# First mixer: rounded part and rest of the tokens moved through one weight load as one 2x256 product

**Profiler page.** One profiled execution on the slowest core, in us unless ns is written; L12 is line 12 of the kernel. 1 busy time (PEld: TensorE's weight loads), 2 busy tenths in 40 slices (PEclk: granted clock), 3 DMA queues, 4 the chain that ended last, 5 costly groups with the idle time before them and its releaser, 6 DMA issues.

```text
span 2080.1 us, 27383 instructions
## 1 busy us (share of the span) xinstructions
PE 2042.3 (98%) x10878; PEld 1742.7 (84%) x10878; DVE 1754.4 (84%) x2191; ACT 1402.5 (67%) x1740; POOL 56.5 (3%) x80
## 2 busy tenths in 40 slices
PE   9999999999999999999999999999999999999997
PEld 8889999988888777888897888888888888888886
DVE  4786878779998877778779899988999999999898
ACT  4567455557777656444647777877778777787774
POOL 0000000000000000000000000000000000000000
PEclk9999999999999999999999999999999999999999
DMA  8754786569999944687626999999999999999994
GB/s 345 309 224 164 302 321 245 203 260 390 382 381 379 355 168 163 262 335 269 265 80 267 375 375 386 364 383 373 380 390 370 385 367 390 382 378 375 389 395 188
DMA packets 57546, 661.31 MB, mean 318 GB/s; under 512 B 6592, under 2 KB 7488, under 8 KB 16064
## 3 DMA queue, kind: packets, MB, share of 16 engines
q1 hardware_dynamic: 45232, 594.69, 73.4%
q0 software_dynamic: 10528, 58.73, 7.5%
q10 hardware_dynamic: 1648, 6.03, 0.7%
HBM read 647.89 MB, written 11.54 MB: 317 GB/s over the span
## 4 chain that ended last, share of the span: by engine, by line
PE 69%; DVE 14%; DMA 12%; ACT 3%; issue 2%; SPq 0%; DVEq 0%; ACTq 0%
PE psum L2857 42%; PE psum L2588 15%; DVE stage_lo L2225 9%; DMA ring<-moe_w_down_in 7%; PE psum L2571 3%; DMA ring<-w_in 3%; DMA ring<-moe_w_up_in 1%; ACT stage_hi L1608 1%; PE psum L2550 1%; DMA ring<-w_in_in 1%; PE psum L3060 1%; PE psum L2506 1%; DVE h_lo L2439 1%; DMA ring<-moe_w_gate_in 1%; DVE ring_split L1893 1%
## 5 line engine op out<-in xcount | busy, mean ns | idle before, releaser
L2225 DVE TENSOR_TENSOR stage_lo<-ring,stage_hi 128x1024 fp32r<-128x1024 f32 (+1 forms) x934 | 1091.0, 1214 | 101.1 <-ACT stage_hi L1608 93.4
L1608 ACT ACTIVATE stage_hi<-ring 128x1024 fp32r<-128x1024 f32 (+1 forms) x934 | 943.8, 1051 | 291.3 <-PE psum L2857 100.2
L2857 PE MATMUL psum<-stage_hi,x_hi 128*128 128x512 f32 (+1 forms) x1344 | 528.9, 394 | 1.7 <-DVE stage_lo L2225 1.7
L2857 PE MATMUL psum<-stage_hi,x_lo 128*128 128x512 f32 (+1 forms) x1344 | 521.1, 388 | 0.0
L2857 PE MATMUL psum<-stage_lo,x_hi 128*128 128x512 f32 (+1 forms) x1344 | 519.9, 387 | 0.0
L2857 PEld LDWEIGHTS psum<-stage_hi,x_lo 128*128 128x128 f32 x1344 | 252.3, 188 | 53.1
L2857 PEld LDWEIGHTS psum<-stage_hi,x_hi 128*128 128x128 f32 x1344 | 252.5, 188 | 52.3 <-DVE stage_lo L2225 2.7
L2857 PEld LDWEIGHTS psum<-stage_lo,x_hi 128*128 128x128 f32 x1344 | 252.9, 188 | 49.1
L2588 PE MATMUL psum<-mixer_split 128*128 128x256 f32 x1296 | 263.9, 284 | 2.3 <-DVE mixer_split L1927 1.8
L2857 PE MATMUL psum<-stage_hi,h_hi 128*128 128x512 f32 x656 | 258.6, 394 | 5.2 <-DVE h_lo L2439 5.1
L2857 PE MATMUL psum<-stage_lo,h_hi 128*128 128x512 f32 x656 | 255.7, 390 | 0.0
(11 more groups left out here) (318 smaller groups left out, 1874.9 us busy)
## 6 DMA issues: line engine op xcount, KB each, us to landing
ring<-moe_w_gate_in SPq DMA_DIRECT2D x56, 2048.0 KB, 10.0
ring<-moe_w_up_in SPq DMA_DIRECT2D x56, 2048.0 KB, 10.0
ring<-moe_w_down_in SPq DMA_DIRECT2D x56, 2048.0 KB, 10.1
ring<-w_in SPq DMA_DIRECT2D x48, 2048.0 KB, 10.4
ring<-w_in_in SPq DMA_DIRECT2D x15, 2048.0 KB, 9.9
arena<-ada_w_in POOLq DMA_DIRECT2D x22, 1024.0 KB, 8.8
mixer_tiles<-ada_w_in POOLq DMA_DIRECT2D x16, 1024.0 KB, 7.3
ring<-w_branch_in SPq DMA_DIRECT2D x5, 2048.0 KB, 8.6
```

The lines of the kernel that those rows point to most:

```text
L1608: act.activation(chunk_view(stage_hi, f, side, p, c), chunk_source(f, side, p, c), ACT.Copy)\
L2225: dve.tensor_tensor(chunk_view(stage_lo, f, side, p, c), chunk_source(f, side, p, c), chunk_view(stage_hi, f, side, p, c).bitcast(F32), AL ...
L2857: ins = pe.matmul(dst, a, b, start=start, stop=stop)
```

**Starting point.**

| what | value |
| --- | --- |
| median of 3 runs | 2081.14 us (2079.56 to 2081.5) |
| span of the profiled execution | 2080.1 us |
| TensorE, products | 2042.3 us busy (98%) |
| VectorE | 1754.4 us busy (84%) |
| ScalarE | 1402.5 us busy (67%) |
| chain that ended last | PE 69%, DVE 14%, DMA 12%, ACT 3% |
| stretch 280 to 320 us | PE 40.00, DVE 28.92, ACT 18.16 us busy |

**Computes.**

```python
def first_block(x, mem, w_in, ...):
    proj = x @ w_in[l]
    da_q, da_k, da_v, r_q, r_k, r_v, r_g, m_q, gate_logits = jnp.split(proj, SPLIT_POINTS, axis=-1)
    y_da = diff_attention(...)                      # 8 heads
    y_ret = silu(r_g) * retention(r_q, r_k, r_v)    # 4 heads
    m_k, m_v = jnp.split(mem @ w_mem_kv[l], 2, axis=-1)
    y_mem = memory_attention(m_q, m_k, m_v)         # 4 heads
    gates = jax.nn.sigmoid(gate_logits + b_gate[l]).reshape(B, S, N_BRANCH, D)
    branches = jnp.stack([y_da, y_ret, y_mem], axis=2)
    branch_d = jnp.einsum('bsnc,ncd->bsnd', branches, w_branch[l])
    merged = jnp.sum(gates * branch_d, axis=2)
    x = layer_norm(DEEPNORM_ALPHA * x + merged @ w_o[l], ln1_g[l], ln1_b[l])
    ...                                             # mixture of experts, then a second block of two layers
```

**Patch.** Jobs of eight names (da_q, da_k, m_q, branch0, gate1, m_k, branch2, w_o), apart from the first of da_q and the last of w_o, take the wide form: 8 x 4 - 2 = 30 jobs. Their rounded weights are loaded once for each row block, and one product moves both parts of the tokens through them, 2x256 columns, into a bank of their own for each block of 128 outputs. The product of the weights' rest and the tokens' rounded part stays apart, with 256 columns, and is added in PSUM to the half that holds hi x hi. A job so holds two banks, and the two halves of each are summed afterwards: ScalarE copies one half to SBUF and VectorE adds the other. Gates take their sigmoid from SBUF after this sum, and branches are multiplied by the gate after it. For w_o VectorE takes both halves in two passes. The tensors of the tokens' parts are laid so that both parts are reached with one stride, and banks and waits are given out accordingly.

```diff
+WIDE = ("da_q", "da_k", "m_q", "branch0", "gate1", "m_k", "branch2", "w_o")
+ONE_BANK = (("da_q", 0), ("w_o", 3))
+def is_wide(s):
+    return s[0] == "gemm" and s[1] in WIDE and s[1:] not in ONE_BANK
...
+    def both_parts(a, k):
+        low, high = sorted(split_at_words[a])
+        return bass.AP(tensor=all_split, offset=low + k * T, ap=[[ARENA + OVER, P], [high - low, 2], [1, T]])
+
+    def sum_of_highs(a):
+        return int(split_at_words[a][0] > split_at_words[a][1])
+
+    def wide_sums(s):
+        b, half = bank_of[s], sum_of_highs(SPLIT_OF[s[1]])
+        return (psum[:, b:b + 2, half * T:(half + 1) * T], psum[:, b:b + 2, (1 - half) * T:(2 - half) * T])
...
     def give_bank(s, value):
-        b = OWN_BANK.get(s)
+        b, width = OWN_BANK.get(s), 2 if is_wide(s) else 1
         if b is None:
-            b, in_turn[0] = in_turn[0], (in_turn[0] + 1) % BANKS
+            b = in_turn[0] + in_turn[0] % width
+            b, in_turn[0] = b % BANKS, (b + width) % BANKS
...
# ScalarE
+        def copy_highs(dst, s, scale=1.0):
+            act.wait_ge(job_done, done[s])
+            act.activation(dst, wide_sums(s)[0], ACT.Copy, scale=scale).then_inc(high_copied, 1)
...
+                    if is_wide(s):
+                        act.wait_ge(*branch_merged(n - 1, i))
+                        copy_highs(gate[:, 2 * i:2 * i + 2, :], s)
+                        evacuated(s)
+                        wide_gate(2 * i, n)
...
# VectorE
+        def add_rests(dst, s, scale=1.0):
+            dve.wait_ge(high_copied, copied_jobs.index(s) + 1)
+            if scale == 1.0:
+                ins = dve.tensor_tensor(dst, wide_sums(s)[1], dst, ALU.add)
+            else:
+                ins = dve.scalar_tensor_tensor(dst, wide_sums(s)[1], scale, dst, ALU.mult, ALU.add)
+            ins.then_inc(bank_free[job_bank(s)], 1)
+
+        def wide_branch(s, n):
+            _, _, i = s
+            mg, gt = merged[:, 2 * i:2 * i + 2, :], gate[:, 2 * i:2 * i + 2, :]
+            part = gtmp if n else mg
+            add_rests(part, s)
+            evacuated(s)
+            dve.wait_ge(*gate_ready(("gemm", f"gate{n}", i)))
+            if n == 0:
+                dve.tensor_tensor(mg, mg, gt, ALU.mult).then_inc(branch_set, 1)
+                return
+            settle(dve.tensor_tensor(gtmp, gtmp, gt, ALU.mult))
+            dve.wait_ge(*branch_merged(n - 1, i))
+            dve.tensor_tensor(mg, mg, gtmp, ALU.add).then_inc(branch_set if n == 1 else merged_set, 1)
...
+                    if is_wide(s):
+                        highs, rests = wide_sums(s)
+                        z_part = z[:, 2 * i:2 * i + 2, :]
+                        settle(dve.scalar_tensor_tensor(z_part, xT[:, 2 * i:2 * i + 2, :], ALPHA1, highs, ALU.mult, ALU.add))
+                        dve.tensor_tensor(z_part, z_part, rests, ALU.add).then_inc(bank_free[b], 1)
+                        continue
...
# TensorE, in split_product
+                    if is_wide(s):
+                        for wide_one in ((False, True) if k == KT - 1 else (True, False)):
+                            if wide_one:
+                                ins = pe.matmul(bank(b + m), hi[:, k, :], both_parts(SPLIT_OF[a], k), start=(k == 0),
+                                                stop=(k == KT - 1))
+                            else:
+                                ins = pe.matmul(bank(b + m, 2, T)[:, half, :], lo[:, k, :], x_hi[:, k, :], start=False,
+                                                stop=False)
+                        continue
                     for j, (wt, xt) in enumerate(((hi, x_hi), (hi, x_lo), (lo, x_hi))):
                         ins = pe.matmul(bank(b, 2, T)[:, m, :], wt[:, k, :], xt[:, k, :], start=(k + j == 0),
                                         stop=(k == KT - 1 and j == 2))
```

More of the change, by code:

```diff
@@ L355, in sem @@
         return ctx.enter_context(nc.semaphore(name))
[L357 to L362, removed]
+    ring, ring_split = [], []
+    for n in range(FF_SLOTS):
+        with nc.sbuf_tensor(f"ring_split{n}", [P, SLOT], F32R) as tile:
+            pass
+        ring_split.append(tile)
+        ring.append(ctx.enter_context(nc.sbuf_tensor(f"ring{n}", [P, SLOT], F32)))
     counts_i = ctx.enter_context(nc.sbuf_tensor("counts_i", [P, N1], I32))
@@ L367, in build @@
     psum = ctx.enter_context(nc.psum_tensor("psum", [P, BANKS, 512], F32))
-    with nc.sbuf_tensor("mixer_tiles", [P, OVER], F32) as over_mixers:
+    with nc.sbuf_tensor("all_split", [P, ARENA + OVER], F32R) as all_split:
         pass
-    with nc.sbuf_tensor("mixer_split", [P, OVER], F32R) as over_split:
-        pass
+    arena_split, over_split = all_split[:, 0:ARENA], all_split[:, ARENA:]
+    arena = ctx.enter_context(nc.sbuf_tensor("arena", [P, ARENA], F32))
+    over_slots, over_slots_split = [], []
+    with ExitStack() as passing:
+        for n in range(2):
+            with nc.sbuf_tensor(f"over_slot_split{n}", [P, SLOT], F32R) as tile:
+                pass
+            over_slots_split.append(tile)
+            over_slots.append(passing.enter_context(nc.sbuf_tensor(f"over_slot{n}", [P, SLOT], F32)))
+        with nc.sbuf_tensor("mixer_tiles", [P, OVER - OVER_SLOTS], F32) as over_mixers:
+            pass
     stage_hi = ctx.enter_context(nc.sbuf_tensor("stage_hi", [P, STAGES, 1024], F32R))
@@ L393, in scratch @@
         n = int(np.prod(shape))
-        v = over_mixers[:, at:at + n]
+        v = over_mixers[:, at - OVER_SLOTS:at - OVER_SLOTS + n]
         return v.rearrange("p (a b) -> p a b", b=shape[1]) if len(shape) == 2 else v
@@ L401, in slot @@
     def slot(s, a, words=SLOT):
-        v = ring[:, s * SLOT:s * SLOT + words] if s < FF_SLOTS else scratch((s - FF_SLOTS) * SLOT, words)
+        v = (ring + over_slots)[s][:, 0:words]
         return v.rearrange("p (a b) -> p a b", a=a)
@@ L488, in build @@
                              tiles_split(over_split, M_MIX, KT, T))}
+    split_at_words = {"yda": (ARENA + M_LOGIT, ARENA + M_YDA), "x": (R_MEM, ARENA + M_MERGED),
+                      "x_late": (A_PHASE + 2 * T, R_X), "mem": (ARENA + M_YDA, R_MEM), "yret": (ARENA + M_YDA, ARENA + M_RG),
+                      "ymem": (ARENA + M_YDA, R_MEM), "merged": (ARENA + M_RG, ARENA + M_MERGED)}
+    def both_parts(a, k):
[6 more added lines that the diff above has]
+        return (psum[:, b:b + 2, half * T:(half + 1) * T], psum[:, b:b + 2, (1 - half) * T:(2 - half) * T])
     def split_part(a, i):
@@ L553, in build @@
     merged_set = sem("merged_set")
+    high_copied, gate_set, branch_set = sem("high_copied"), sem("gate_set"), sem("branch_set")
     ln_part, ln_stats, ln_root, ln_shifted = sem("ln_part"), sem("ln_stats"), sem("ln_root"), sem("ln_shifted")
@@ L661, in build @@
         filled_before += f["x_parts"] * f["n"]
-    bank_of, use_of, uses, done, plan_end = {}, {}, [0] * BANKS, {}, []
-    in_turn = [0]
+    bank_of, use_of, uses, done, plan_end, open_after = {}, {}, [0] * BANKS, {}, [], {}
+    in_turn, holder = [0], [None] * BANKS
     def give_bank(s, value):
-        b = OWN_BANK.get(s)
+        b, width = OWN_BANK.get(s), 2 if is_wide(s) else 1
         if b is None:
-            b, in_turn[0] = in_turn[0], (in_turn[0] + 1) % BANKS
+            b = in_turn[0] + in_turn[0] % width
+            b, in_turn[0] = b % BANKS, (b + width) % BANKS
         bank_of[s], use_of[s], done[s] = b, uses[b], value
         uses[b] += 1
+        open_after[s] = [holder[n] for n in range(b, b + width) if holder[n]]
+        for n in range(b, b + width):
+            holder[n] = (bank_free[b], uses[b])
     at = 0
@@ L699, in bank_through, with branch_merged, gate_ready @@
         return bank_free[bank_of[s]], use_of[s] + 1
+    gate_jobs = [q for q in plans[0] if is_wide(q) and q[1] in ("r_g", "gate0", "gate1", "gate2")]
+    copied_jobs = [q for q in plans[0] if is_wide(q) and q[1] != "w_o"]
+    set_branches = [q for q in plans[0] if q[0] == "gemm" and (q[1] == "branch1" or q[1] == "branch0" and is_wide(q))]
+    query_scale = {"da_q": (D // (2 * DA_H)) ** -0.5, "m_q": (D // MEM_H) ** -0.5}
+    def branch_merged(n, i):
+        s = ("gemm", f"branch{n}", i)
+        return ((merged_set, i + 1) if n == 2 else
+                (branch_set, set_branches.index(s) + 1) if s in set_branches else bank_through(s))
+    def gate_ready(s):
+        return (gate_set, gate_jobs.index(s) + 1) if is_wide(s) else bank_through(s)
     gemm_src = {}
@@ L752, in staged_source @@
         s = panel[("gemm", q[1], q[2] - q[2] % 2)][0]
[L753 to L757, removed]
+        wt = (ring_split + over_slots_split if split else ring + over_slots)[s][:, :].rearrange("p (a b) -> p a b", a=KT)
         return wt[:, 2 * c:2 * c + 2, :] if q[1] in TURNED else wt[:, :, c * P:(c + 1) * P]
@@ L761, in staged_hi @@
         width = PANEL if q[1] in TURNED else P
+        if hi_home[n] < OVER_SLOTS:
+            return tiles_split(over_slots_split[1], hi_home[n] - SLOT, 1024 // width, width)
```

(65 more changed lines are left out.)

**Estimate beforehand.** TensorE was taken to set the pace in the first 430 us, its products back to back. A 2.7 us saving against waits of 0.9, 1.35 and 1.2 us gave +0.8 us, no change: 2081.5 us forecast, range 2076 to 2087.

**Outcome.** New time over old: 1.0035, so close to no change.

The changed kernel takes 2088.36 us (median; 2087.28 to 2091.04) beside 2081.14 us: a ratio of 1.0035, 95% interval 1.0025 to 1.0046. It is slower by 7.2 us, just outside the range that was given.

The account below looks back on a forecast made before the run.

Parts of the forecast that it names:

- 0.9 + 1.35 + 1.2: Added waits: three jobs in branch2 and w_o, the wait before w_o, and jobs sharing VectorE with modulation sums, in us.
- a shared weight load is worth next to nothing: All 30 jobs: one 512-column product against two of 256 saves 0.006 us per row block, 2.7 us over 480.
- branch2 and w_o lose about 2.3 us: Branch2 and w_o part: copy and addition outlast a 1.1 us slack, adding 0.9 us and 1.35 us of TensorE waits.
- three small waits: Branch2 and w_o part: TensorE waits some 0.3 us more at each of three jobs, 0.9 us together.
- 1.35 us more before w_o: Before w_o: the existing 0.74 us wait grows by 1.35 us, the copy and VectorE pass with hand-over.
- the jobs which share VectorE with the modulation sums lose 1.2 us: Jobs sharing VectorE with the modulation sums: 1.2 us allowed for added delay.
- holding two banks is free: All 30 wide jobs: the forecast's sum has no term for the second bank each job holds.
- its rivals: Faster: fixed product cost twice as large, 5.8 us saved, about 2075 us; slower: VectorE queue waits over 7 us; 0.23 each.
- the prediction's sum of +0.8: Whole change: -2.7 + 0.9 + 1.35 + 1.2 = +0.8 us, taken as no change, chance 0.54 within 0.2%.
- The way to the slower side: Slower outcome: would need waits of over 7 us from VectorE's queue; chance 0.23.
- TensorE waits at most 0.74 us beside these jobs: First 430 us, kernel before: largest wait seen beside the changed jobs is 0.74 us, before w_o.

**Why the prediction was wrong.**

The prediction was 2081.5 us, no change, within 2076 to 2087 us; measured were 2088.4 us, ratio 1.0035 (1.0025 to 1.0046).

**The main cause.** The two-step sum of the halves puts a ScalarE copy and a VectorE addition between a job's last product and what waits for it, and makes both engines' queues wait for each other. With wide products and two banks kept and only this sum left out, the kernel took 2082.2 us, ratio 1.0004 (0.9995 to 1.0012), against 1.0035. In the traces the sum is worth 6.5 us: the first mixer, from its first split product to the first transposition of its norm, took 412.7 us with it and 407.7 without, 1.5 of these for a stretch of half clock that the other trace does not have. The prediction had 3.45 us for it (0.9 + 1.35 + 1.2). The second cause is that each job holds two of eight banks: with nothing but this changed, the kernel took 2085.6 us, ratio 1.0014 (1.0004 to 1.0023), and the stage was 3.3 us longer. The wide product gives 2.6 us back. The parts, 6.5 + 3.3 - 2.6, are the 7.2 us by which the stage grew (405.5 to 412.7 us); they must add up to it, since each is the difference between two neighbours in one row of four kernels. The timed ratios, which don't rest on single traces, give 6.5, 2.9 and 2.1 us for the same three.

**That a shared weight load is worth next to nothing: right.** The prediction took 2.7 us from the spacing of products. The pair that was put in takes 0.350 us and the three narrow products 0.354 to 0.356, which is 2 to 3 us over 480 row blocks. A weight load shows 0.19 us in the trace, but it runs beside the product before it.

**That branch2 and w_o lose about 2.3 us: right.** It was reckoned as three small waits, 0.9 us, and 1.35 us more before w_o. The three small waits are 0.2, 0.2 and 0.35 us, and the one before w_o grew from 0.74 to 2.05 us. The stretch grew by 2.4 us; against the kernel with the sum left out, whose products are as short, it is 2.7 us. The chain behind a branch2 job in the changed kernel, from its timeline:

```profile
391.43 0.60 ACT L1370 ACTIVATE mixer_tiles<-psum 128x512 f32<-128x512 f32 x1 [0.15 <-PE psum L2725]
392.64 0.68 DVE L1997 TENSOR_TENSOR mixer_tiles<-psum,mixer_tiles 128x512 f32<-128x512 f32 x1
393.36 0.69 DVE L2014 TENSOR_TENSOR mixer_tiles<-mixer_tiles 128x512 f32<-128x512 f32 x1
394.09 0.69 DVE L2016 TENSOR_TENSOR mixer_tiles<-mixer_tiles 128x512 f32<-128x512 f32 x1
394.81 0.63 ACT L1443 ACTIVATE all_split<-mixer_tiles 128x512 fp32r<-128x512 f32 x1 [2.78 <-DVE mixer_tiles L2016]
395.48 0.69 DVE L2049 TENSOR_TENSOR all_split<-mixer_tiles,all_split 128x512 fp32r<-128x512 f32 x1 [0.70 <-ACT all_split L1443]
396.43 2.36 DVE L1990 TENSOR_TENSOR ring_split<-ring,over_slot_split 128x1024 fp32r<-128x1024 f32 x2 [0.26 <-ACT over_slot_split L1391]
397.80 0.47 PE L2725 MATMUL psum<-all_split,over_slot_split 128*128 128x512 f32 x1 [0.19 <-DVE ring_split L1990]
```

L1370 is the copy and L1997 the addition. Everything down to the next weights' rest (L1990) stands behind them, and the next product comes when the first of its two chunks is done.

**That the jobs which share VectorE with the modulation sums lose 1.2 us: wrong, the term was too small.** This was an allowance, not a reading. These are gate1 and m_k above all. From the last retention head to m_v, where they stand, the stage was 62.1 us with the two-step sum and 58.6 without it: 3.5 us. The chain of waits of the changed kernel shows one case whole, behind a gate1 job (start us, us, what):

```profile
266.04 0.61 ACT mixer_tiles L1370
266.67 0.70 DVE mixer_tiles L1997
267.82 0.49 ACT mixer_tiles L1375
268.31 0.53 ACT all_split L1443
268.87 2.50 DVE all_split L2049 x4
271.38 1.24 DVE ring_split L1990
272.75 0.47 PE psum L2725
```

The gate's sigmoid (L1375) used to read PSUM as soon as the job was done. Now ScalarE copies, stands until VectorE has added, and only then takes the sigmoid; the tokens' parts of the memory (L1443, L2049) and the next weights' rest stand in the same queues behind it, and TensorE waits 1.2 us. Waits of 1.4 and 0.5 us at 254 and 285 us are of the same kind, and each wait also costs about 0.25 us more until products are at their spacing again: the two steps around the wait at 272.75 us take 1.90 us, and 0.46 us where nothing waits. By the Trainium skill ("TensorE: Matmul & The Clock Gate", "Architectural detail: the array is 16× 32×32, not 1× 128×128") ScalarE and VectorE take their instructions strictly first in, first out. The trace agrees: four modulation passes of 1.22 us that VectorE began at 44.9 us before, in the middle of a da_k job, begin at 46.8 us now, behind the addition for that job.

**That holding two banks is free: wrong, this step was missing.** The prediction's sum put it at nothing and none of its rivals named it, though the diff shows it and eight banks given out in turn can be written down. The second m_q job now wants a bank that the last attention head's norm frees late, and waits 2.3 us for it. With that one job put back into one bank the wait was gone and the ratio fell from 1.0035 to 1.0020 (1.0011 to 1.0029). The wait and the slow start behind it are some 2.5 us of the 3.3 us that holding two banks costs; the rest is open. With this step at 3.3 us the prediction's sum of +0.8 becomes +4.1 us, and with the term of the jobs beside the modulation sums at 3.5 instead of 1.2 us, +6.4 us: slower, not the same.

**The way to the slower side was right in part.** "Waits of over 7 us from VectorE's queue" stood there, and slower had a chance of 0.23. The wide product now waits 11.0 us in all, where the products that it replaces waited 1.8 us. But 2.3 of the 9.2 us more are the wait for a bank, so that VectorE's queue alone brings 6.9 us.

**That TensorE waits at most 0.74 us beside these jobs: misread.** The trace of the kernel before has waits of 1.0, 0.8 and 0.8 us between the m_q and branch0 jobs, where retention heads stand, and one of 1.2 us in the da_v jobs. It cost the forecast little: the three between m_q and branch0 grew from 2.5 to 3.1 us in all.

**What to carry to other kernels.**

Price a cheaper product by the spacing of products in the trace, start to start, never by the time of a weight load, which may be hidden. Then price what it asks of the engines behind it at the places where the next operand is made in the same queue: here a 0.68 us pass after each of 30 jobs cost next to nothing where nothing waited behind it, and where it stood between a result and its user one of them made a wait 1.1 us longer. And where a change takes more buffers a job from a ring, write the ring out job by job, before and after, and look for the one that comes round to a late holder.

**What was not expected of the hardware.**

A wait can cost more than its length. In three of the kernels that were tried, TensorE stood idle for 1.1 us, ran eight short products, stood idle for 2.3 us, and then got a granted clock of 0.50, the lower of its two levels (1.2 GHz), for 3 us: a wide and a narrow product took 0.64 us together instead of 0.35. That is 1.5 us on top of the wait. In the changed kernel's profiled execution the same two waits left the clock at 1.00, as they did in the kernel with narrow products into two banks (1.0 and 2.3 us), so two traces can differ by 1.5 us for a reason that no instruction shows. In two more kernels the same drop came behind the wait in w_o, of 2.0 and 2.7 us; in the changed kernel that wait was 2.05 us and the clock stayed. Lengths read from single traces are set against each other here only where the drop is taken out or stands in both. The Trainium skill ("TensorE: Matmul & The Clock Gate", "What's actually happening") says that the throttled clock is the default and activity releases it, which is the direction seen here.
